# Gated delta-rule scan: decay sums as rows from memory in place of per-step products

## The edit

One PE transpose turns the sums of all steps, directions and heads (`dec.cum`, 96 columns) into 96 rows of 128; ACT copies them to SBUF, and SP stores them to a new tensor in memory, `decay_rows`. SP then fetches for each later step and direction the four rows of its heads, repeated on all 128 partitions, into one of two buffers `RW[:, d, s % 2]`, one step or more ahead. ACT reads `gap` and `rowexp` there from step 1 on; step 0 keeps its products (`first_sums`). In PE the products of the later steps are gone; `kturn` no longer waits for `rowexp` but for the step before having read the bank (`kend`), and the first `ks` waits for the copy of the turned rows, whose bank it takes.

```diff
--- before.py
+++ after.py
@@ -1029,9 +1029,11 @@
     POM = ["a1", "a2", "attn"] + [f"a{s}" for s in SMALL[2:]]
     halves = (slice(0, TOP), slice(TOP, P))
     with ExitStack() as own, core.stage("pe_f", "pe_b", "dve_f", "dve_b", "act_f", "act_b", "pool_f", "pool_b",
-                                        "rows_f", "rows_b", "cleared") as (
-            block, pe_f, pe_b, dve_f, dve_b, act_f, act_b, pool_f, pool_b, rows_f, rows_b, cleared):
-        rowm = [Marks(x, "rows") for x in (rows_f, rows_b)]
+                                        "cleared", "summed_f", "summed_b", "rows_turned", "rows_copied", "rows_kept",
+                                        "rows_f0", "rows_f1", "rows_b0", "rows_b1") as (
+            block, pe_f, pe_b, dve_f, dve_b, act_f, act_b, pool_f, pool_b, cleared, summed_f, summed_b, rows_turned,
+            rows_copied, rows_kept, rows_f0, rows_f1, rows_b0, rows_b1):
+        first_rows, rows_here = (summed_f, summed_b), ((rows_f0, rows_f1), (rows_b0, rows_b1))
         pem = [Marks(x, *PEM) for x in (pe_f, pe_b)]
         dvm = [Marks(x, *DVM) for x in (dve_f, dve_b)]
         acm = [Marks(x, *ACM) for x in (act_f, act_b)]
@@ -1052,6 +1054,10 @@
         AT = core.sb(own, "d_attn", 2, GQ, P)
         R = E
         S = core.sb(own, "d_state", 2, GQ, P)
+        RW = core.sb(own, "d_rows", 2, 2, GQ, P)
+        turned = core.sb(own, "d_rows_turned", P)
+        ROWS = TT * 2 * GH
+        row_dram = core.row_dram[0:ROWS, :]
 
         B = [[core.bank[4 * d + i][:].rearrange("p (h c) -> p h c", c=P) for i in range(4)] for d in (FWD, BWD)]
         flat = "p h c -> p (h c)"
@@ -1095,6 +1101,16 @@
         @block.sync
         def _(sp):
             core.ring.feed(sp, last_load)
+            sp.wait_ge(rows_copied, 1)
+            sp.dma_start(row_dram, turned[0:ROWS, :]).then_inc(rows_kept, 16)
+            sp.wait_ge(rows_kept, 16)
+            for s in range(1, TT):
+                for d in (FWD, BWD):
+                    if s >= 3:
+                        wait(sp, acm[d], s - 2, "rowexp")
+                    n = (ORDER[d][s] * 2 + d) * GH + h0
+                    sp.dma_start(RW[:, d, s % 2], row_dram[n:n + GQ, :].partition_broadcast(P)) \
+                        .then_inc(rows_here[d][s % 2], 16)
 
         @block.gpsimd
         def _(pool):
@@ -1166,17 +1182,14 @@
                                      start=True, stop=True)
                 return last
 
-            def cumulated(s):
+            def first_sums():
 
                 for d in (FWD, BWD):
-                    t = ORDER[d][s]
-                    if s:
-                        wait(pe, acm[d], s - 1, "rowexp")
-                        wait(pe, dvm[d], s - 1, "kend")
+                    t = ORDER[d][0]
                     for h in range(GQ):
                         last = pe.matmul(B[d][0][:, h, :], dec.g[:, t, d, h0 + h:h0 + h + 1].to_broadcast([P, P]),
                                          core.tri[:, d, :], start=True, stop=True)
-                    last.then_inc(rowm[d].sem, 1)
+                    last.then_inc(first_rows[d], 1)
 
             def gram(d, s):
 
@@ -1185,7 +1198,9 @@
                     wait(pe, acm[d], s - 1, "new")
                 each(d, s, "gram", B[d][1], lambda h: kT[:, h, cols], lambda h: kT[:, h, cols])
 
-            cumulated(0)
+            first_sums()
+            pe.transpose(B[BWD][3][0:ROWS, 0, :], dec.cum[:].rearrange("p t d h -> p (t d h)"), core.ident[:]) \
+                .then_inc(rows_turned, 1)
             for d in (FWD, BWD):
                 gram(d, 0)
             for s in steps():
@@ -1196,7 +1211,10 @@
                     each(d, s, "qk", B[d][2], lambda h: kT[:, h, cols], lambda h: qT[:, h, cols])
                 for d in (FWD, BWD):
                     cols = slice(chunk_cols(ORDER[d][s]), chunk_cols(ORDER[d][s]) + P)
-                    wait(pe, acm[d], s, "rowexp")
+                    if s:
+                        wait(pe, dvm[d], s - 1, "kend")
+                    else:
+                        wait(pe, acm[d], s, "rowexp")
                     for h in range(GQ):
                         last = pe.transpose(B[d][0][:, h, :], kT[:, h, cols], core.ident[:])
                     last.then_inc(pem[d].sem, 1)
@@ -1204,6 +1222,7 @@
                         wait(pe, dvm[d], s - 1, "state")
                     else:
                         pe.wait_ge(cleared, 1)
+                        pe.wait_ge(rows_copied, 1)
                     each(d, s, "ks", B[d][3], lambda h: kT[:, h, cols], lambda h: S[:, d, h, :])
                 for d in (FWD, BWD):
                     wait(pe, pom[d], s, "a1")
@@ -1246,8 +1265,6 @@
                             last = (blocks(d, s, small_bank(d, 1), UW[:, d, 1], C[:, d]) if n == 1 else
                                     from_places(d, UW[:, d, 1], C[:, d]))
                         last.then_inc(pem[d].sem, 1)
-                if s + 1 < TT:
-                    cumulated(s + 1)
                 for d in (FWD, BWD):
                     wait(pe, dvm[d], s, "rb")
                     wait(pe, dvm[d], s, f"uv{TOP}")
@@ -1269,20 +1286,27 @@
             for s in steps():
                 for d in (FWD, BWD):
                     t = ORDER[d][s]
-                    wait(act, rowm[d], s, "rows")
+                    rows = RW[:, d, s % 2] if s else B[d][0]
+                    if s:
+                        act.wait_ge(rows_here[d][s % 2], 16 * ((s + 1) // 2))
+                    else:
+                        act.wait_ge(first_rows[d], 1)
                     if s:
                         wait(act, pom[d], s - 1, "attn")
                         wait(act, pem[d], s - 1, "new")
                     for h in range(GQ):
 
-                        last = act.activation(G[:, d, h, :], B[d][0][:, h, :], ACT.Abs, scale=-1.0,
+                        last = act.activation(G[:, d, h, :], rows[:, h, :], ACT.Abs, scale=-1.0,
                                               bias=dec.cum[:, t, d, h0 + h:h0 + h + 1])
                     last.then_inc(acm[d].sem, 1)
                     wait(act, acm[d], s, "gap")
                     act.activation(E[:, d], G[:, d], ACT.Exp, scale=-1.0).then_inc(acm[d].sem, 1)
                     if s:
                         wait(act, pem[d], s - 1, "o")
-                    act.activation(QS[:, d], B[d][0], ACT.Exp).then_inc(acm[d].sem, 1)
+                    act.activation(QS[:, d], rows, ACT.Exp).then_inc(acm[d].sem, 1)
+                if s == 0:
+                    act.wait_ge(rows_turned, 1)
+                    act.activation(turned[0:ROWS, :], B[BWD][3][0:ROWS, 0, :], ACT.Copy).then_inc(rows_copied, 1)
                 for size in LEVELS[1:]:
                     for d in (FWD, BWD):
                         rows = far_rows(d)[1] if size == TOP else slice(0, P)
@@ -3491,6 +3515,7 @@
         core = Core(nc, ctx, dram)
         core.ring = Ring(nc, ctx, 3)
         core.x_dram = nc.dram_tensor("residual", (T, D), F32, kind="Internal").ap()
+        core.row_dram = nc.dram_tensor("decay_rows", ((TT - TC) * 2 * SH, P), F32, kind="Internal").ap()
         core.h_dram = nc.dram_tensor("normed", (T, D), F32, kind="Internal").ap()
         plan(core)
         constants(core)
```

## The program it belongs to

```python
gcum = jnp.cumsum(gc, axis=-1)
decay = jnp.exp(jnp.where(tril, gcum[..., :, None] - gcum[..., None, :], -jnp.inf))
lower = jnp.where(strict, jnp.einsum('nbhid,nbhjd->nbhij', kb, kc) * decay, 0.0)
rhs = jnp.concatenate([vc * bc[..., None], kb * jnp.exp(gcum)[..., None]], axis=-1)
sol = lax.linalg.triangular_solve(eye + lower, rhs, left_side=True, lower=True, unit_diagonal=True)
attn = jnp.where(tril, jnp.einsum('nbhid,nbhjd->nbhij', qc, kc) * decay, 0.0)
...
v_new = u_i - jnp.einsum('bhck,bhkv->bhcv', w_i, S)
o = (jnp.einsum('bhck,bhkv->bhcv', q_i * jnp.exp(g_i)[..., None], S)
     + jnp.einsum('bhij,bhjv->bhiv', a_i, v_new))
S = S * jnp.exp(g_last) + jnp.einsum('bhck,bhcv->bhkv', k_i * jnp.exp(g_last - g_i), v_new)
```

## Where the time went without the edit

| what | value |
|---|---|
| median of 3 runs (lowest, highest) | 4554.02 us (4551.96, 4556.55) |
| the profiled execution's own time | 4561.68 us |
| its span in the profile | 4559.9 us |
| PE busy over the span | 4017.9 us, 88% |
| DVE busy | 1994.3 us, 44% |
| ACT busy | 974.1 us, 21% |
| POOL busy | 435.7 us, 10% |
| the products of `cumulated` (L1177) | 192 PE records of 275 ns median, from 268.0 to 827.6 us |

### Profiler output for the unedited kernel

One profiled execution on the slowest core, in us unless ns is written; L12 is line 12 of the kernel. 1 busy time (PEld: TensorE's weight loads), 2 busy tenths in 40 slices (PEclk: granted clock), 3 DMA queues, 4 the chain that ended last, 5 costly groups with the idle time before them and its releaser, 6 DMA issues. The chain is left out here.

```text
span 4559.9 us, 68311 instructions
## 1 busy us (share of the span) xinstructions
PE 4017.9 (88%) x29026; PEld 2680.5 (59%) x29026; DVE 1994.3 (44%) x3697; ACT 974.1 (21%) x2345; POOL 435.7 (10%) x454
## 2 busy tenths in 40 slices
PE   5989999995999969899899687765998999898998
PEld 2578558773444436685787532322447888457877
DVE  2667556654222123553665511112235445565445
ACT  2433334412000022351442100001122000341000
POOL 0023013200111110130220011100000000000000
PEclk8999989997999989899899799998989999999999
DMA  5410320026999961101002499996201222122221
GB/s 198 169 36 2 139 102 2 2 80 230 385 388 384 395 210 37 38 1 56 19 20 93 155 373 392 393 394 235 95 5 67 81 92 85 59 79 74 78 89 51
DMA packets 236494, 659.36 MB, mean 145 GB/s; under 512 B 15697, under 2 KB 33054, under 8 KB 236190
## 3 DMA queue, kind: packets, MB, share of 16 engines
q1 hardware_dynamic: 221598, 634.01, 36.9%
q0 software_dynamic: 14592, 20.98, 2.2%
HBM read 631.88 MB, written 23.07 MB: 144 GB/s over the span
## 5 line engine op out<-in xcount | busy, mean ns | idle before, releaser
L713 PE MATMUL bank<-hT_b,weight_ring 128*128 128x384 f32 x1792 | 589.7, 489 | 2.7 <-PEq L178 2.1
L713 PEld LDWEIGHTS bank<-hT_b,weight_ring 128*128 128x128 f32 x1792 | 337.6, 190 | 248.0 <-issue 23.3
L2879 PE MATMUL bank<-weight_ring,xs_b 128*32 128x512 f32 x2640 | 314.7, 628 | 66.6 <-DMA weight_ring<-in_moe_w_up 60.3
L2879 PE MATMUL bank<-weight_ring_extra_b,xs_b 128*32 128x512 f32 x2480 | 275.4, 594 | 32.2 <-DMA weight_ring_extra_b<-in_moe_w_up 32.2
L2112 PE MATMUL bank<-mixed_b,swiglu_sums_b 128*128 128x256 f32 x1056 | 239.5, 384 | 7.5 <-DVE swiglu_sums_b L2159 7.5
L2879 PEld LDWEIGHTS bank<-weight_ring,xs_b 128*32 128x32 f32 x2640 | 83.7, 115 | 272.6 <-issue 182.2
L2936 ACT ACTIVATE moe_silu_b<-bank 128x256 f32<-128x256 f32 x80 | 25.5, 383 | 1003.5 <-PE bank L2879 1003.5
L2947 DVE TENSOR_SCALAR xs_b<-bank,factor_b,mod_b 128x64 f32<-128x64 f32 (+1 forms) x384 | 95.4, 325 | 297.0 <-PE bank L2862 297.0
L2112 PEld LDWEIGHTS bank<-mixed_b,swiglu_sums_b 128*128 128x128 f32 x1056 | 203.5, 193 | 36.7 <-issue 8.2
L2879 PEld LDWEIGHTS bank<-weight_ring_extra_b,xs_b 128*32 128x32 f32 x2480 | 78.6, 110 | 207.3 <-issue 176.2
L2848 POOL DMA_INDIRECT residual<-moe_out_b,slot_row_parts x80 | 124.0, 1550 | 728.2 <-DVE moe_out_b L2961 713.6
(11 more groups left out here) (522 smaller groups left out, 7162.8 us busy)
## 6 DMA issues: line engine op xcount, KB each, us to landing
weight_ring_extra_b<-in_moe_w_down SPq DMA_DIRECT2D x34, 2048.0 KB, 26.0
weight_ring<-in_moe_w_gate SPq DMA_DIRECT2D x66, 1024.0 KB, 16.7
weight_ring<-in_moe_w_up SPq DMA_DIRECT2D x66, 1024.0 KB, 20.2
weight_ring_extra_b<-in_moe_w_gate SPq DMA_DIRECT2D x62, 1024.0 KB, 17.2
weight_ring_extra_b<-in_moe_w_up SPq DMA_DIRECT2D x62, 1024.0 KB, 19.1
weight_ring<-in_moe_w_down SPq DMA_DIRECT2D x30, 2048.0 KB, 23.6
weight_ring<-in_ada_w SPq DMA_DIRECT2D x24, 2048.0 KB, 8.2
weight_ring<-in_ssd_w_in SPq DMA_DIRECT2D x12, 2048.0 KB, 7.9
```

The source lines that it names most:

```text
L713: last = pe.matmul(acc, w[:, k, c * P:(c + 1) * P], hT[:, k, h * half:(h + 1) * half], start=(k == 0), stop=(k == KT - 1))
L2879: last = pe.matmul(in_bank(g)[lanes[c], :], xs[:, e % 2, kt, g * GROUP:(g + 1) * GROUP], w[:, k, :, c * COLS:(c + 1) * COLS], start=(kt == 0),
```

## A guess before measuring

The scan was taken to be bound by a chain hopping between engines, not by an engine or memory. 4554 - 17.5 (products removed) + 2 (starts of both calls) = 4538.5 us, 8 times in 10 between 4533 and 4546 us.

## On the chip

Run time stayed within half a per cent, down by 0.4%.

The changed kernel takes 4530.91 us, median of 11 runs (4520.35 to 4550.9), against 4551.96 us for the kernel before in 11 runs beside it. The ratio is 0.996 with a 95% interval of 0.9945 to 0.9975: 11 to 25 us gained, the sign beyond doubt, the size not well fixed. The ratio alone stands for 18 us, the two medians lie 21 us apart. Timed once more in a later set, it was 4533.92 us (12 runs) against 4549.82 us (17 runs), ratio 0.9969 (0.9953 to 0.9984).

The account below looks back on a forecast made before the run.

Parts of the forecast that it names:

- The direction: Whole kernel: the change makes it faster, chance 0.82; no change 0.13, slower 0.05.
- the main mechanism: Scan: `cumulated` holds up `new` in a chain hopping between engines; without its products `new` starts 1.7 to 1.9 us earlier.
- Where the products stand: End of a scan step: PE's 16 passes stand in the chain ahead of `new`, costing 1.7 to 1.9 us.
- The size: Scan: five product blocks in each call, ten in all, removed for about 17.5 us gained.
- Rows that come for nothing: Later scan steps: moved work is hidden, as rows are fetched a step ahead and transfer queues are all but empty.
- The start of a call: Step 0: first `ks` waits for ACT's copy, about 1.1 us later; cost 1 us a call, 2 us for both.
- The feared loss of clock: Scan: PE's granted clock falls from 1.00 to 0.93, costing some 28 us, near 4567 us; chance of slower 0.05.

## Review

### Why the prediction was right

The forecast was 4538.5 us within 4533 to 4546, from 4554.02 us before. Measured was a ratio of 0.996 (0.9945 to 0.9975), which from 4554.02 us gives 4535.8 us, within the range; the median itself, 4530.91 us, beside 4551.96 us for the kernel before, lies 2 us under it, and 4533.92 us in a second timing lies within. The direction and the main mechanism hold. The main cause is one: in each of the first five steps of both calls, PE issued the next step's 16 passes of `cumulated` (the sums of decays along the free axis) between the last level and `new` (the product for the new values), where ACT, the output, the state and the next step waited for `new`. With them gone a step takes 32.38 us in place of 34.15.

- *Where the products stand.* The prediction said that all of their 1.7 to 1.9 us lie in the chain. They do: with the products put back alone, read by nobody, a step is again 34.16 us and the kernel takes 4549.94 us; with each of them made twice in the kernel before, a step takes 35.95 us.
- *The size.* Ten times 1.75 us were forecast, 17.5 us; ten times 1.78 us were measured, 17.8 us.
- *Rows that come for nothing.* The prediction called the store and the fetches hidden. They are: a fetch lands in 3.1 us and is issued some 20 us or more ahead, and with rows fetched and products present a step is as long as before the change.
- *The start of a call.* This step missed, in its cause and in its size. The prediction said that the first `ks` (the product of the keys with the state) would wait for ACT's copy of the turned rows, would come about 1.1 us later, and would cost 1 us a call. The copy held up nothing. The timeline of the kernel before (first three lines) and of the kernel after:

```profile
268.24 0.91 DVE L1332 MEMSET d_state_b<- 128x1024 f32 x1 [1.08 <-PEq L178]
271.26 1.95 PE L1132 MATMUL bank<-kT_b 128*128 128x128 f32 x16
275.27 1.06 PE L1132 MATMUL bank<-d_state_b,kT_b 128*128 128x128 f32 x8
```
```profile
268.44 0.91 DVE L1356 MEMSET d_state_b<- 128x1024 f32 x1 [1.08 <-PEq L178]
271.74 0.42 PE L1202 MATMUL bank<-ident_b,gdn_cum_b 128*96 128x128 f32 x1
271.95 2.99 PE L1148 MATMUL bank<-kT_b 128*128 128x128 f32 x16
...
275.93 0.26 ACT L1309 ACTIVATE d_rows_turned_b<-bank 96x128 f32<-96x128 f32 x1
...
276.57 0.60 PE L1219 MATMUL bank<-ident_b,kT_b 128*128 128x128 f32 x4
277.01 1.06 PE L1148 MATMUL bank<-d_state_b,kT_b 128*128 128x128 f32 x8
```

The copy takes 0.26 us, not 0.4 to 0.6, and is over at 276.19 us, before PE even reaches the turning of the keys (276.57 us) that precedes `ks`. Counted from the clearing of the state, `ks` still comes 1.54 us later than before (8.57 against 7.03 us), but PE is late by itself. The transpose sets it back by 0.21 us, from its start to that of the Gram products (the products of keys with keys). The rest goes with the clock: the Gram products take 2.99 us here and 1.95 us in the kernel before, since the granted clock stood at 0.50, the lower level of 1.2 GHz, until about 274 us here and until about 271 us there. Had it risen as early as in the kernel before, PE would have come to `ks` 7.03 + 0.21 = 7.24 us after the clearing, by an estimate from these rows, and would have waited half a microsecond for the copy, which ends 7.75 us after it; no start with turned rows shows this.

What reaches the first copy of the new values is less. Windows from the clearing of the state to that copy (length first, granted clock third from the end), in the kernel before, the kernel after, the kernel before with the products moved into PE's pauses between the levels (two starts), and the one with each product made twice (two starts):

```profile
268.24:300.44 32.20, 28.50 (x506) 24.58 (x507) 24.30 (x58) 14.20 (x44) 12.09 (x14) 0.96 0.01 2
```
```profile
268.44:299.41 30.97, 28.03 (x491) 24.24 (x492) 24.32 (x58) 14.35 (x44) 12.10 (x14) 0.91 0.13 38
```
```profile
271.06:302.76 31.70, 30.27 (x506) 26.29 (x507) 24.41 (x58) 14.18 (x44) 12.10 (x14) 0.91 0.01 2
651.79:683.13 31.34, 29.38 (x506) 25.40 (x507) 24.30 (x58) 14.18 (x43) 12.09 (x14) 0.94 0.01 2
```
```profile
268.38:302.37 33.99, 30.34 (x522) 26.43 (x523) 24.31 (x58) 14.19 (x44) 12.10 (x14) 0.96 0.01 2
661.94:696.27 34.33, 31.25 (x522) 27.47 (x523) 24.32 (x58) 14.18 (x43) 12.10 (x14) 0.92 0.01 2
```

Of the 1.78 us saved 1.23 are left, so this start is 0.55 us longer than that of the kernel before. But it also had the lower clock, 0.91 against 0.96, and the last two kernels, which turn no rows, have starts that differ by 0.36 and 0.34 us in the same way. So some 0.35 us of the 0.55 are clock, and about 0.2 us a call, an estimate from these windows, are left for turning the rows. Whether turning them also has a part in when the clock rises is not settled.

The sum by steps is then 10 x 1.78 - 2 x 0.2 = 17.4 us, ratio 0.9962 (16.7 us and 0.9963 with the whole 0.55 us). Both lie in both intervals. The first timing's ratio, 18 us, agrees; its medians lie 21 us apart, nearly 4 us more than the sum, which is within the noise of the interval, and no run shows a further gain. The profiled executions differ by even 41 us (4559.9 and 4518.6 us). Half of it is not the change's: behind the last copy of the new values, where the program is the same in all kernels, the six traces (two of the changed kernel) take 3673 to 3698 us, and the two compared here lie 20 us apart in that part alone.

The feared loss of clock, to 0.93 over the whole scan, did not come about: in the first profiled execution nine of the ten steps behind the starts ran at a granted clock of 1.00, one at 0.95, and low stretches were met in both kernels. A small loss is not ruled out: in the second timing the mean granted clock was 0.945 over the 12 runs of the changed kernel and 0.948 over the 17 of the kernel before.

### What to carry to other kernels

Here an engine's program order put work into a chain though no data tied it there: look at what stands between the last result that a consumer needs and the instruction that serves it. The price of that work is the distance between starts in the timeline, and the proof is a run with the same work there for nobody. Work that is known before a loop can come by a transfer issued a step ahead, for which nothing was paid here where transfers took 1% of the time.

### What the runs showed of the hardware

A PE record of 275 ns added only 1.78 us / 16 = 0.11 us, as passes overlap. The Trainium skill's page "Perfetto Trace Analysis" says at its head that matmul busy time is a bad metric for how close a kernel is to its roofline, because matmuls are pipelined. The trace agrees for single records, while the fall of a step's merged busy time (31.37 to 29.58 us) gave the gain to 0.02 us.

The time of one and the same program varies by more than this change gains, and largely goes with TensorE's granted clock: the 12 runs of the changed kernel in the later set went from 4520.53 us at a mean granted clock of 0.949 to 4547.17 us at 0.943, 26.6 us. The moment at which the clock rises differs even between the two calls of one execution: with each product made twice, the Gram products at the start took 1.95 us in the first call and 2.86 us in the second. The Trainium skill's page "TensorE: Matmul & The Clock Gate", in "Part 1: The HAM clock gate (the "warmup" mystery)", says that the moment at which the clock rises varies from run to run; these two starts agree with that. A single pair of profiles is therefore no measure of a change of 17 us: with each product made twice, the profiled execution had a span of 4546.3 us, 13.6 us less than that of the kernel before, and its median is 16.8 us more.
